# RWKV key norms: the sum of squares given to every channel by one matmul, instead of per head and turned back

**Profiler page.** How to read it: one execution, slowest core, us unless ns; L and a number is a source line. 1 busy time by engine, 2 the same in 40 slices (tenths; PEclk the granted TensorE clock), 3 DMA queues, 4 the chain that set the end, 5 groups by cost and what they waited for, 6 DMA issues and landing times.

```text
span 2322.7 us, 43646 instructions
## 1 busy us (share of the span) xinstructions
PE 2235.8 (96%) x16054; PEld 2038.6 (88%) x16054; DVE 1559.6 (67%) x2400; ACT 974.6 (42%) x1349; POOL 278.3 (12%) x221
## 2 busy tenths in 40 slices
PE   7999999998999999999999999999999999999997
PEld 7999989887789999999999999986667888888886
DVE  5647474735653788867678888889999555555555
ACT  5424243426344444445433333333333544444444
POOL 1000000000000000000122222236664000000000
PEclk9999999999999999999999999999999999999999
DMA  7413141314565556655555555544444566666664
GB/s 239 144 48 117 42 122 37 91 37 136 171 190 169 176 182 181 182 182 183 173 168 167 167 167 167 167 150 145 138 143 145 193 195 195 204 206 205 203 197 155
DMA packets 98850, 364.60 MB, mean 157 GB/s; under 512 B 11088, under 2 KB 11104, under 8 KB 98000
## 3 DMA queue, kind: packets, MB, share of 16 engines
q1 hardware_dynamic: 96192, 351.32, 48.5%
q0 software_dynamic: 2576, 12.16, 1.8%
HBM read 359.23 MB, written 4.19 MB: 156 GB/s over the span
## 4 chain that ended last, share of the span: by engine, by line
PE 80%; DVE 12%; issue 3%; ACT 2%; DMA 1%; POOL 1%; DVEq 0%; SPq 0%; POOLq 0%; ACTq 0%
PE ps L1368 80%; DVE a_lo L1301 2%; DVE lo L839 2%; DVE actg L1256 2%; DVE oneJ L1246 1%; DVE L L1024 1%; DMA raw<-in_peer_v 1%; POOL oneG L486 1%; DMA x_sb<-in_x 0%; ACT hi L541 0%; DVE xc L847 0%; DVE oneI L1246 0%; DVE Tm L1036 0%; DVE TT L1030 0%; ACT x_sq L553 0%
## 5 line engine op out<-in xcount | busy, mean ns | idle before, releaser
L839 DVE TENSOR_TENSOR lo<-raw,hi 128x1024 fp32r<-128x1024 f32 x662 | 854.1, 1297 | 494.2 <-ACT hi L541 490.4
L541 ACT ACTIVATE hi<-raw 128x1024 fp32r<-128x1024 f32 x662 | 695.0, 1058 | 953.0 <-DMA raw<-in_peer_u 439.7
L1368 PE MATMUL ps<-hT_hi,hi 128*128 128x256 f32 x2992 | 865.0, 289 | 4.4 <-DVE rkv L847 3.6
L1368 PE MATMUL ps<-hT_lo,hi 128*128 128x256 f32 x2992 | 848.2, 283 | 0.0
L1368 PE MATMUL ps<-hT_hi,lo 128*128 128x256 f32 x2992 | 847.6, 283 | 0.0
L1368 PEld LDWEIGHTS ps<-hT_hi,hi 128*128 128x128 f32 x2992 | 575.3, 192 | 6.7 <-DVE rkv L847 4.2
L1368 PEld LDWEIGHTS ps<-hT_lo,hi 128*128 128x128 f32 x2992 | 575.9, 192 | 0.1
L1368 PEld LDWEIGHTS ps<-hT_hi,lo 128*128 128x128 f32 x2992 | 575.0, 192 | 0.0
L486 POOL TENSOR_TENSOR oneG<-oneI,parts 128x384 bf16<-128x384 bf16 (+1 forms) x192 | 263.4, 1372 | 860.1 <-DVE oneI L1246 858.9
L1368 PE MATMUL ps<-hi,a_hi 128*128 128x512 f32 x1024 | 322.8, 397 | 3.4 <-DVE a_lo L1301 1.7
L1368 PE MATMUL ps<-lo,a_hi 128*128 128x512 f32 x1024 | 316.6, 390 | 0.0
(11 more groups left out here) (255 smaller groups left out, 1493.6 us busy)
## 6 DMA issues: line engine op xcount, KB each, us to landing
raw<-in_peer_u SPq DMA_DIRECT2D x256, 512.0 KB, 3.5
raw<-in_peer_v SPq DMA_DIRECT2D x256, 512.0 KB, 3.9
raw<-in_w_in SPq DMA_DIRECT2D x86, 512.0 KB, 3.5
raw<-in_w_out SPq DMA_DIRECT2D x32, 512.0 KB, 3.6
raw<-in_wq SPq DMA_DIRECT2D x32, 512.0 KB, 3.6
x_sb<-in_x SPq DMA_DIRECT2D x2, 1024.0 KB, 7.9
x<-in_x POOLq DMA_DIRECT2D x1, 2048.0 KB, 9.3
x_spill<-x POOLq DMA_DIRECT2D x1, 2048.0 KB, 11.6
```

What stands on the lines that cost most here:

```text
L541: nc.scalar.activation(hi[n % NR][:, :], raw[n % NR][:, :], ACT.Copy).then_inc(hi_done, 1)
L839: V.tensor_tensor(lo[n % NR][:, :], raw[n % NR][:, :], hi[n % NR][:, :].bitcast(F32), ALU.subtract).then_inc(lo_done, 1)
L1368: return nc.tensor.matmul(o, lhsT, rhs, start=start, stop=stop, skip_group_check=True)
```

**Starting point.**

| | us |
|---|---|
| median of three runs | 2325.32 (2323.82 to 2325.8) |
| the profiled execution, time | 2324.58 |
| the profiled execution, span | 2322.7 |
| TensorE busy over the span (matmul) | 2235.8 (96%) |
| VectorE busy | 1559.6 (67%) |
| ScalarE busy | 974.6 (42%) |
| the RWKV groups, 78 to 545 us: TensorE / VectorE busy of 467 | 447.33 / 261.08 |

**Task.**

```python
kk = (k * k_k).reshape(B, S, H, N)
kk = kk / jnp.maximum(jnp.sqrt(jnp.sum(kk * kk, axis=-1, keepdims=True)), 1e-12)
...
b_h = kk * a_h
```

**Modification.** The job "ss" becomes one matmul of the block mask (1 where two channels belong to one head) with the 512 squares, so its result already stands at every channel. Root, cap and inverse run on all 512 elements of a partition, the product with kk follows at once on VectorE, and the job "kb" is gone; the ring of banks has one job less per group.

```diff
-RWKV_JOBS = ["zw", "za", "gate", "ss", "kb", "bsum", "vt", "bt", "kt",
+RWKV_JOBS = ["zw", "za", "gate", "ss", "bsum", "vt", "bt", "kt",
...
 # ScalarE
                 wait_full(act, "ss", g)
-                nc.scalar.activation(kn[:, :], bank("ss", g)[:, 0:8], ACT.Sqrt).then_inc(
-                    freed("ss", g), 1)
+                nc.scalar.activation(sq[:, :, :].rearrange("p c t -> p (c t)"), bank("ss", g),
+                                     ACT.Sqrt).then_inc(freed("ss", g), 1)
...
 # VectorE
                 wait_read(dve, "ss", g)
-                link(ts(kn[:, :], kn[:, :], 1e-12, None, ALU.max))
-                link(V.reciprocal(kn[:, :], kn[:, :]))
-                mark(V.tensor_copy(sq[:, :, :].rearrange("p c (k i) -> p (c k) i", i=64),
-                                   kn[:, :].unsqueeze(2).broadcast_to([P, 8, 64])), "kn_done", g + 1)
+                link(ts(sq[:, :, :], sq[:, :, :], 1e-12, None, ALU.max))
+                link(V.reciprocal(sq[:, :, :], sq[:, :, :]))
+                link(V.tensor_tensor(kk[:, :, :], kk[:, :, :], sq[:, :, :], ALU.mult))
...
                 m(2)
-                wait_full(dve, "kb", g)
-                out_of(V.tensor_tensor(kk[:, :, :].rearrange("p c t -> p (c t)"),
-                                       kk[:, :, :].rearrange("p c t -> p (c t)"), bank("kb", g),
-                                       ALU.mult), "kb", g)
                 link(V.tensor_tensor(bb[:, :, :], kk[:, :, :], aT[:, :, :], ALU.mult))
...
 # TensorE
                 pe.wait_ge(sem("sq_done"), g + 1)
-                for c in range(2):
-                    for t in range(NT2):
-                        q = 2 * c + t
-                        ins = mm(o[:, 2 * q:2 * q + 2], sq[:, c, t * P:(t + 1) * P], blk[:, 0:P:64],
-                                 q == 0, q == 3)
-                done(ins, "ss")
+                done(mm(o, blk, sq[:, :, :].rearrange("p c t -> p (c t)"), True, True), "ss")
                 m(2)
-                o = job("kb")
-                pe.wait_ge(sem("kn_done"), g + 1)
-                for q in range(4):
-                    ins = mm(o[:, q * P:(q + 1) * P],
-                             sq[:, q // 2, (q % 2) * P:(q % 2 + 1) * P], ident[:, :], q == 0, q == 3)
-                done(ins, "kb")
                 m(3)
```

More of the change, by code:

```diff
@@ L260, in hybrid_layer_kernel @@
         ST1 = nx("ST1", [P, 2, P])
-        kn = nx("kn", [P, 8])
         gsum, gvar, gsd = (nx(name, [P, NT2, 4]) for name in ("gsum", "gvar", "gsd"))
```

**Predicted.** The prediction took VectorE's chain ahead of the bank's release to bound the RWKV groups, and TensorE the later stages. Group delays of 4.0 + 3.0 + 4.0 + 3.3 = 14.3 us gave 2340 us, between 2335 and 2345.5; slower 92%.

**Effect.** Slower: a run takes 0.98% more time than it did.

| | before | after |
|---|---|---|
| time, us (median of 4 runs each) | 2325.17 (2323.82 to 2325.8) | 2347.6 (2346.93 to 2348.85) |
| ratio, 95% interval | | 1.0098 [1.008, 1.0115] |
| profiled execution: time / span, us | 2324.58 / 2322.7 | 2347.65 / 2345.8 |
| TensorE busy / VectorE busy, us | 2235.8 / 1559.6 | 2238.0 / 1570.4 |
| mean granted TensorE clock | 0.992 | 0.986 |

The account below looks back on a forecast made before the run.

Parts of the forecast that it names:

- The price of the inverse: On VectorE in each RWKV group: the inverse on 512 elements takes 3.7 us, estimated from 175 ns on 4 and 202 on 8.
- The delay of the release: Groups one to three: VectorE's work ahead of freeing the projection tile's bank grows 4.0 us; 4.0, 3.0 and 4.0 show.
- the sum: All four RWKV groups: 4.0 + 3.0 + 4.0 + 3.3 = 14.3 us slower, none made up in the later TensorE-bound stages.
- The last group: Fourth RWKV group: VectorE's own chain already holds the later product (0.70 us), which moves forward, so 3.3 us are lost.
- The turning back: TensorE loses this work, 1.05 us a group; nothing comes back where TensorE waits for the bank's release anyway.
- The way to not slower: Wide inverse takes 0.44 us; VectorE gains 0.75 us a group, TensorE sheds 1.05; near 2326 us; faster 2%, same 6%.

**Why the prediction was right in its direction and wrong in its size.**

The main cause of the measured 22.4 us: the inverse on 512 elements takes 3.35 us of VectorE instead of 0.20, just ahead of the operations that hand TensorE its next low parts and free the bank of its next tile. TensorE waits 5.4 to 6.1 us in each of the four groups, and in that wait its clock falls to half (the granted clock goes from 1.00 to 0.50), so that the tile behind it is slow as well. With one cheap wide operation in place of cap and inverse the kernel took 2328.6 us. With TensorE kept busy in the gap by 40 matmuls that nothing needs, and all else but the order of the banks as in the change, it took 2339.6: about 15 of the 22 us are the delay, and 7 to 8 are the clock.

- The price of the inverse. 3.7 us were estimated from its rows on 4 and 8 elements; it measured 3.35. The slope was taken from two points with 27 ns between them; over the whole range it is 6.25 ns an element. The step held, the term was a little large.
- The delay of the release. 4.0, 3.0 and 4.0 us were forecast for the first three groups. From the start of the squares to the first matmul of the delayed tile (before, in the second group, to the end of the job "kb", which turned the norms back to channels) it grew by 4.0 us (18.60 to 22.63), 3.1 (15.89 to 19.03) and 4.1 (15.76 to 19.86). The way of reckoning held: VectorE's operations are added one by one, and slack is taken off where TensorE was still busy. That the sizes fit so closely is in part luck: the inverse was put 0.35 us too high, and the wider root on ScalarE (598 ns instead of 177), for which VectorE waits 0.46 to 0.49 us longer in these groups, was not in the sum.
- The last group. 3.3 us were forecast, on the ground that VectorE's own chain sets the pace there; 5.6 were measured on the stretch up to the inversion. Of these VectorE stood 2.2 us waiting for TensorE's slow work, so its own chain grew by 3.4; with TensorE kept busy these were 1.1 of 4.4. The term held; the clock was on top.
- The step that failed: the sum, 14.3 us, priced each wait at its own length, as if TensorE took up its work behind it at the speed it had before. The delay itself came out as summed: 4.0, 3.1, 4.1 and 3.4 are 14.6 us. But the tile and its two followers, 6.87 us at full clock, took 8.94, 9.31, 9.49 and 9.56 us: 9.8 us together, which the sum had at nothing. Other stretches at low clock come and go between the kernels (one of 63.42 us in the last group before takes 61.80 after, one of 6.92 in the third takes 8.41), so the net is smaller: the run with TensorE kept busy lies 7 to 8 us below the change, and 22.4 less 14.6 is 7.8.
- The turning back (the job "kb" that is gone). It was said that its 1.05 us a group would bring nothing where TensorE waits anyway. That held, and more: its matmuls had kept TensorE at work in this place, and without them all of the wait is idle. With one wide inverse added to the kernel before and these matmuls left in, the longest of these waits was 4.3 us, the tile behind it was slow in three groups and at full speed in one, and the kernel took 2341.95 us.
- The way to not slower, an inverse at the rate of the other wide operations, did not come about. The run without an inverse, with one wide operation less than this, took 2328.6 us, 4.4 above the kernel before measured beside it, where the prediction put the time of this way near 2326: TensorE still waited 2.6 us in the first group, with the tile behind it at 8.37 us.

The inverse is not costly as work. Moved behind the release, with the same instructions, it left the time at 2345.5 us, because TensorE then waited 1.8 us in another place and ran the scores at half clock; with 14 matmuls that nothing needs ahead of the first scores it took 2328.2. That pair differs only by TensorE's added work, 1.7 us a group; the faster one does more, and what sets it apart in the trace is the granted clock of the scores (1.00 against 0.50 from 113 to 118 us in the first group).

**What to carry to other kernels.**

Before an operation is widened, look at its time per element at two sizes: the wide cap and product cost 0.8 and 1.4 ns an element here (427 and 693 ns for 512), the inverse 6.5, so it belongs on the narrowest form of the data. Price a wait of TensorE with the tile behind it, at both levels of the clock, and not by its length alone. Where matmuls are removed or work is moved, look for the gap that it opens on TensorE: matmuls that look useless may be what keeps the clock up.

**What the runs showed of the hardware that was not expected.**

- The length of a wait alone does not decide whether the clock falls. With the inverse left out, TensorE waited 2.60 us ahead of 99.64 and 2.66 us ahead of 452.95; the clock fell behind the first (0.80 from 99.6 to 108) and stayed at 1.00 behind the second (452 to 464). With the inverse moved, the clock fell behind a wait of 1.8 us in the first group (1.00 until 110 us, 0.50 from 112). What else decides was not tried.
- The kernel before paid for this too: in its last group TensorE waits 2.74 us for the squares, and the granted clock is 0.50 from 442 to 444 us and 0.75 from there to 450.
- Added work on TensorE made a kernel faster twice: 160 matmuls in the change by about 8 us, and 56 by 17 us in the kernel with the inverse moved.
- The inverse on VectorE took 3352 or 3353 ns for 128x512 in all four groups.
